# A joined opening, W_o's quarters in four places, and the norm of every attention tile moved to ScalarE

## The chip, the cores and the metric

One core of one Trainium2 chip runs the whole program in one launch. Its engines are PE (TensorE), ACT (ScalarE), DVE (VectorE), POOL (GpSimd) and SP (SyncE, which here only issues transfers). The metric is device time in microseconds of that core; lower is better.

## The reference, cut to what matters

One layer of a diffusion trunk over 2048 latent tokens and 256 context tokens, width 1024, 16 heads of 64 in 4 groups, all in float32.

```python
mod = silu(c) @ ada_w + ada_b                    # shift1, scale1, gate1, shift2, scale2, gate2
u, uc = x * (1 + scale1) + shift1, ctx * (1 + scale1c) + shift1c
q, k, v = split(u @ w_qkv); rope(q), rope(k)     # context: k and v of uc @ w_qkv, no rope
o = softmax([q k_ctx, q k_window, sink]) [v_ctx, v_window]     # windows of 3 x 128 keys
x1 = layer_norm(alpha * x + gate1 * (o @ w_o), ln1_g, ln1_b)
t = x1 * (1 + scale2) + shift2
aff = softmax(t @ router)                        # 16 experts, each takes its best 256 tokens
y = expert_ffn(t, top_k(aff)); out = layer_norm(alpha * x1 + gate2 * y, ln2_g, ln2_b)
```

## The kernel before

The program is a row of blocks, each with one instruction stream per engine, with a barrier of all engines between two blocks: `modulation`, `projection`, `attention`, `choice` and `experts`. Within a block the engines meet by semaphores only, and each engine takes its stream strictly in the order written. A float32 product is made of three matmuls (hi x hi, hi x lo, lo x hi), so every operand is split: ACT copies it into the high half, and DVE or POOL subtracts that from the source for the low half.

`modulation` (lines 88 to 167) loads the first 2048 columns of `ada_w` in four pieces of 2 MB into a ring of three, on SP's queue, and sums them on PE (L152). In the meantime ACT's queue brings `w_qkv` in six pieces of 1 MB (`w_raw`, L130), ACT and DVE split them (L138, L161), and ACT's queue brings the tables cos and sin (L143). The sum, two rows of 2048, is stored to `scratch["mod"]` (L123).

`projection` (lines 172 to 555) reads the four parts back as rows broadcast to 128 partitions (`mod_rows`, L285), adds 1 to the scales (L413), and then goes over 18 tiles of 128 tokens, the two of context first. Each step s is a pipeline over three tiles. POOL scales and shifts tile s + 1 in place (`modulate`, L332 and L334). PE projects tile s - 1 in up to three blocks of 512 columns (L508), transposes tile s into `ps_x` (`turn_x`, L494), and transposes heads of tile s - 2 (`turn_heads`, L521). ACT and DVE split `ps_x` into `u_hi` (L399) and `u_lo` (L482), DVE rotates, ACT and DVE split q and k (`split_hi` L365 and L366, `split_lo` L419 and L421), ACT moves the turned heads out (`move`, L381), SP stores them. One piece of the remaining 4096 columns of `ada_w` is summed per tile, too. At the beginning ACT's queue issues four stores of zeros, the pads at both ends of k and v (L357, L359).

`attention` (lines 560 to 1205) runs over tiles i and in each over four head groups g. The order within a group is written out by hand for each engine in `ORDER`, `ORDER_ACT`, `ORDER_DVE` and `ORDER_POOL`. The letters that matter here, with the lines of the instructions, are: S scores on PE, M their maximum on DVE (L977), E the exponentials on ACT (L867), I the inverse of their sum on DVE (L984), N on POOL the division of the four heads (`normalise`, L776), T transposes on PE (L1129), H and V their high half on ACT and low half on DVE (`pt_hi` L874, `pt_lo` L991), P and L the products with v on PE (L1142, L1145), A, J, C the joining and splitting of o, O the product with W_o on PE (L1157), G and D gate and residual on DVE. Group g of tile i makes the scores of that group, and transposes and products of the group two places earlier. The output tile two places back gets its variance on DVE (N, L1039 and L1041), its reciprocal root and norm on POOL (Z, L794 and L799), the token row on POOL (T, L808 and L810) and the residual row on POOL (R, L816 and L818). The tile three places back gets its router logits, whose softmax ends with F on DVE: the reciprocal L1011 and `aff` L1013. For the last tile the shift is made by DVE (L1047), the norm by ACT (L911) and the token row by DVE (L1054, L1056).

W_o comes in four quarters of 1 MB through one buffer: at the head of group g of tile 0 ACT issues quarter g once the quarter before it is split (L845), at the end of that group ACT makes the high half (L850), and at the head of the next body step of POOL the low half is made (L769).

```python
                wait(act, wo_hi_done, n)
                wait(act, wo_lo_done, n)
                act.dma_start(wo_raw[:], ...[:, :, n * WOC:(n + 1) * WOC]).then_inc(wo_loaded, 16)
```

`choice` and `experts` follow: top 256 of each expert, gather, three matrix products with streamed weights (L1890, L1255, L1258), and scatter.

Of the kernel before, what the change touches and what calls it, by code (L numbers as in the profile page):

```python
# [29 lines left out]
P = 128  # L30
# [57 lines left out]
def modulation(nc, d, io, scratch, const, wqkv_hi, wqkv_lo):  # L88


    NCH = 2 * d.D // BANK
    RING = 3
    WC = BANK // 2
    ada = io["ada_w"][0].rearrange("(p k) n -> p k n", k=d.KD)
    wq = io["attn_w_qkv"][0].rearrange("(k p) n -> p k n", p=P)
    c_act = const["c_act"]
    with ExitStack() as ctx:
        sb = lambda n, s, t=F32: ctx.enter_context(nc.sbuf_tensor(n, s, t))
        sem = lambda n: ctx.enter_context(nc.semaphore(n))
        c_in = sb("c_in", [P, 2, d.KD])  # L100
        ada_raw = [sb(f"ada_raw{b}", [P, d.KD, BANK]) for b in range(RING)]
        bias = sb("bias", [2, 2 * d.D])
        mod = sb("mod", [2, 2 * d.D])
        w_raw = [sb(f"w_raw{b}", [P, d.KD, WC]) for b in range(2)]
        ps = [ctx.enter_context(nc.psum_tensor(f"mod_ps{n}", [P, BANK], F32)) for n in range(NCH)]
        c_loaded, c_ready, bias_loaded = sem("c_loaded"), sem("c_ready"), sem("bias_loaded")
        ada_loaded = [sem(f"ada_loaded{n}") for n in range(NCH)]
        mod_summed, mod_ready, mod_stored = sem("mod_summed"), sem("mod_ready"), sem("mod_stored")
        w_loaded = [sem(f"w_loaded{b}") for b in range(2)]
        tables_loaded = sem("tables_loaded")  # L110
        w_hi_done, w_lo_done = sem("w_hi_done"), sem("w_lo_done")
        block = ctx.enter_context(nc.Block())

        @block.sync
        def _(sp):
            sp.dma_start(c_in[:, 0, :], io["c"][0].rearrange("(p k) -> p k", k=d.KD)).then_inc(c_loaded, 16)
            sp.dma_start(c_in[:, 1, :], io["c_ctx"].rearrange("(p k) -> p k", k=d.KD)).then_inc(c_loaded, 16)
            sp.dma_start(bias[:], io["ada_b"][0:1, 0:2 * d.D].broadcast_to([2, 2 * d.D])).then_inc(bias_loaded, 16)
            for n in range(NCH):
                wait(sp, mod_summed, n - RING + 1)  # L120
                sp.dma_start(ada_raw[n % RING][:], ada[:, :, n * BANK:(n + 1) * BANK]).then_inc(ada_loaded[n], 16)
            sp.wait_ge(mod_ready, NCH)
            sp.dma_start(scratch["mod"][:, 0:2 * d.D], mod[:]).then_inc(mod_stored, 16)  # L123
            sp.wait_ge(mod_stored, 16)

        @block.scalar
        def _(act):
            def load(n):
                wait(act, w_lo_done, n - 1)
                act.dma_start(w_raw[n % 2][:], wq[:, :, n * WC:(n + 1) * WC]).then_inc(w_loaded[n % 2], 16)  # L130

            load(0)
            load(1)
            act.wait_ge(c_loaded, 32)
            act.activation(c_act[:], c_in[:], ACT.Silu).then_inc(c_ready, 1)
            for n in range(d.QKV // WC):
                act.wait_ge(w_loaded[n % 2], 16 * (n // 2 + 1))
                act.activation(wqkv_hi[:, :, n * WC:(n + 1) * WC], w_raw[n % 2][:], ACT.Copy).then_inc(w_hi_done, 1)  # L138
                if n + 2 < d.QKV // WC:
                    load(n + 2)  # L140
                if n == 1:
                    for table in ("cos", "sin"):
                        act.dma_start(const[table][:], io[table].rearrange("(t p) h -> p t h", p=P)).then_inc(tables_loaded, 16)  # L143
            act.wait_ge(tables_loaded, 32)

        @block.tensor
        def _(pe):
            pe.wait_ge(c_ready, 1)
            for n in range(NCH):
                pe.wait_ge(ada_loaded[n], 16)  # L150
                for k in range(d.KD):
                    last = pe.matmul(ps[n][0:2, :], c_act[:, :, k], ada_raw[n % RING][:, k, :], start=(k == 0), stop=(k == d.KD - 1))  # L152
                last.then_inc(mod_summed, 1)

        @block.vector
        def _(dve):
            dve.wait_ge(bias_loaded, 16)
            for n in range(d.QKV // WC):
                dve.wait_ge(w_hi_done, n + 1)
                cols = slice(n * WC, (n + 1) * WC)  # L160
                dve.tensor_tensor(wqkv_lo[:, :, cols], w_raw[n % 2][:], wqkv_hi[:, :, cols].bitcast(F32),  # L161
                                  ALU.subtract).then_inc(w_lo_done, 1)
                if n >= 2:
                    m = n - 2
                    dve.wait_ge(mod_summed, m + 1)
                    cols = slice(m * BANK, (m + 1) * BANK)
                    dve.tensor_tensor(mod[:, cols], ps[m][0:2, :], bias[:, cols], ALU.add).then_inc(mod_ready, 1)

# [1815 lines left out]
```

## Time and profile before

| what | value |
|---|---|
| three runs, median (lowest to highest) | 3595.61 us (3594.16 to 3597.11) |
| the profiled execution | 3597.35 us |
| its span, first to last instruction | 3595.6 us |
| PE busy | 3364.2 us (94%) |
| DVE, ACT, POOL busy | 58%, 42%, 25% |
| mean granted TensorE clock | 0.969 |

A time of an instruction is counted from the span's start. A line name as L508 is the line in the kernel. An engine's idle time matters only where PE, busy 94% of the span, stands too. A name with q, as ACTq, is that engine's queue of issued transfers. The granted clock is 1.00 at 2.4 GHz and 0.50 at 1.2 GHz.

### The profile page before, as it was taken

The page shows a single profiled execution, that of the slowest core. Times are in us where ns is not written, and L with a number is a line of the kernel's source. Part 1 is how long each engine was busy: PE and PEld are TensorE (multiplying, and loading weights), DVE is VectorE, ACT ScalarE, POOL GpSimd, SP SyncE. Part 2 cuts the span into 40 slices and gives each one's busy share as a digit, 9 for nine tenths or more (in the row PEclk, how much of TensorE's full clock was granted, in tenths as well). Part 3 has the DMA queues.
Part 4 walks back from the last instruction along what each step waited for, and adds up shares of the span by engine and source line. Part 5 has one row for each costly group of instructions (what it writes and reads, how often), then busy time and mean ns, then how long its engine had stood idle before and what let it go on. Part 6 is the DMA issues. An engine that isn't in the chain of part 4 may idle for free.

```text
span 3595.6 us, 48323 instructions
## 1 busy us (share of the span) xinstructions
PE 3364.2 (94%) x17056; PEld 2718.3 (76%) x17056; DVE 2068.0 (58%) x2360; ACT 1518.7 (42%) x1889; POOL 884.3 (25%) x704
## 2 busy tenths in 40 slices
PE   4999849999999839999999999999999999999997
PEld 1888637777777628888888888888888888888785
DVE  2555437777777655555555555555555455555666
ACT  1222246666666514333444344343443443343443
POOL 1334135666666610000000000000000000000556
PEclk8999869999999959999999999999999999999998
DMA  7355433333333235656656556556566566566773
GB/s 241 119 178 164 162 110 98 101 111 97 109 111 105 84 130 183 199 178 209 199 198 200 188 196 210 182 205 198 186 210 204 173 207 210 187 207 200 251 270 136
DMA packets 340684, 620.66 MB, mean 173 GB/s; under 512 B 18276, under 2 KB 104324, under 8 KB 338564
## 3 DMA queue, kind: packets, MB, share of 16 engines
q1 hardware_dynamic: 313640, 569.69, 46.7%
q0 software_dynamic: 10080, 36.97, 4.4%
q10 hardware_dynamic: 16896, 13.11, 1.2%
q8 instruction: 41, 0.67, 0.1%
q14 instruction: 27, 0.22, 0.0%
HBM read 545.64 MB, written 74.09 MB: 172 GB/s over the span
## 4 chain that ended last, share of the span: by engine, by line
PE 58%; DVE 2%; POOL 1%; ACT 1%; issue 1%; DMA 0%; POOLq 0%; DVEq 0%; ACTq 0%
PE ps_a L1890 28%; PE ps_b L1890 28%; PE ps_et L1831 2%; DVE w_lo L1258 1%; POOL rstd L1587 0%; PE ps_i L1821 0%; ACT w_hi L1255 0%; DVE stats L1718 0%; DMA xg<-tok_scr,index 0%; POOL tile L1593 0%; DMA spare<-res_scr,index_near 0%; POOL tile L1591 0%; POOL spare L1591 0%; POOL spare L1593 0%; DVE y L1741 0%
## 5 line engine op out<-in xcount | busy, mean ns | idle before, releaser
L1258 DVE TENSOR_TENSOR w_lo<-raw,w_hi 128x2048 fp32r<-128x2048 f32 x384 | 896.7, 2335 | 972.6 <-ACT w_hi L1255 972.6
L1255 ACT ACTIVATE w_hi<-raw 128x2048 fp32r<-128x2048 f32 x384 | 735.6, 1916 | 1277.7 <-PE ps_a L1890 678.2
L1659 POOL DMA_INDIRECT res_scr<-y,index_out x30 | 67.0, 2234 | 1603.9 <-DVE y L1712 1484.7
L1890 PE MATMUL ps_b<-w_hi,xt_hi 128*128 128x512 f32 x1024 | 402.7, 393 | 0.0
L1890 PE MATMUL ps_a<-w_hi,xt_hi 128*128 128x512 f32 x1024 | 400.5, 391 | 0.0
L1890 PE MATMUL ps_b<-w_hi,xt_lo 128*128 128x512 f32 x1024 | 399.4, 390 | 0.0
L1890 PE MATMUL ps_b<-w_lo,xt_hi 128*128 128x512 f32 x1024 | 399.2, 390 | 0.0
L1890 PE MATMUL ps_a<-w_hi,xt_lo 128*128 128x512 f32 x1024 | 399.1, 390 | 0.0
L1890 PE MATMUL ps_a<-w_lo,xt_hi 128*128 128x512 f32 x1024 | 398.6, 389 | 0.0
L991 DVE TENSOR_TENSOR pt_lo<-ps_pt,pt_hi 128x512 fp32r<-128x512 f32 x320 | 217.6, 685 | 125.6 <-ACT pt_hi L874 124.4
L867 ACT ACTIVATE prob<-ps_s,neg_max 128x641 f32<-128x641 f32 x256 | 203.0, 794 | 125.8 <-DVE neg_max L977 119.5
L874 ACT ACTIVATE pt_hi<-ps_pt 128x512 fp32r<-128x512 f32 x320 | 188.9, 596 | 155.6 <-PE ps_pt L1129 129.9
L776 POOL TENSOR_SCALAR prob<-prob,inv 128x641 f32<-128x641 f32 x256 | 202.7, 816 | 119.1 <-DVE inv L984 119.1
L977 DVE TENSOR_REDUCE neg_max<-ps_s 128x1 f32<-128x641 f32 x256 | 206.0, 815 | 42.1 <-PE ps_s L1107 40.9
L1890 PEld LDWEIGHTS ps_a<-w_hi,xt_lo 128*128 128x128 f32 x1024 | 192.4, 188 | 40.5
L1890 PEld LDWEIGHTS ps_b<-w_hi,xt_lo 128*128 128x128 f32 x1024 | 192.2, 188 | 40.4
L1890 PEld LDWEIGHTS ps_a<-w_lo,xt_hi 128*128 128x128 f32 x1024 | 192.4, 188 | 39.8
L1890 PEld LDWEIGHTS ps_a<-w_hi,xt_hi 128*128 128x128 f32 x1024 | 192.5, 188 | 39.7
L1890 PEld LDWEIGHTS ps_b<-w_lo,xt_hi 128*128 128x128 f32 x1024 | 192.4, 188 | 39.0
L1890 PEld LDWEIGHTS ps_b<-w_hi,xt_hi 128*128 128x128 f32 x1024 | 192.4, 188 | 38.9
L1129 PE MATMUL ps_pt<-ident,prob 128*128 128x128 f32 x1280 | 189.0, 277 | 33.1 <-POOL prob L776 30.5
L1890 PE MATMUL ps_a<-w_hi,ht_hi 128*128 128x512 f32 x512 | 205.9, 402 | 0.0
(239 smaller groups left out, 6348.2 us busy)
## 6 DMA issues: line engine op xcount, KB each, us to landing
raw<-in_moe_w SPq DMA_DIRECT2D x192, 2048.0 KB, 8.0
k_in<-kt_scr SPq DMA_DIRECT2D x64, 384.0 KB, 4.1
ada_raw<-in_ada_w SPq DMA_DIRECT2D x16, 1024.0 KB
qt_scr<-qt_out SPq DMA_DIRECT2D x16, 1024.0 KB, 4.6
q_in<-qt_scr SPq DMA_DIRECT2D x64, 256.0 KB, 3.6
v_in<-v_scr SPq DMA_DIRECT2D x64, 192.0 KB, 3.5
ada_raw<-in_ada_w SPq DMA_DIRECT2D x4, 2048.0 KB, 17.5
x_in<-in_x SPq DMA_DIRECT2D x16, 512.0 KB, 5.7
```

The costliest lines, as they stand in the source:

```text
L776: last = pool.tensor_scalar(prob[g][:, h, :], prob[g][:, h, :], inv[g][:, h:h + 1], 1.0, ALU.mult, ALU.mult)
L867: act.activation(prob[g][:, h, :], ps_s[h % 2][:, W0:C1 + 1], ACT.Exp, bias=neg_max[g % 2][:, h:h + 1], accum_out=total[g][:, h:h + 1]).th ...
L874: act.activation(pt_hi[(KB * g + j) % 2][:], ps_t[BANK_OF[place]][:], ACT.Copy).then_inc(pt_hi_done, 1)
L977: dve.tensor_reduce(neg_max[g % 2][:, h:h + 1], ps_s[h % 2][:, W0:C1 + 1], AX_X, ALU.max, negate=True).then_inc(maxed, 1)
L991: dve.tensor_tensor(pt_lo[b][:], ps_t[BANK_OF[place]][:], pt_hi[b][:].bitcast(F32), ALU.subtract).then_inc(pt_lo_done, 1)
L1129: last = pe.transpose(ps_t[BANK_OF[place]][:, h, :], prob[g][:, h, j * P:(j + 1) * P], const["ident"][:])
L1255: eng.activation(self.w_hi[b][:], src, ACT.Copy).then_inc(self.w_hi_done, 1)
L1258: eng.tensor_tensor(self.w_lo[b][:], src, self.w_hi[b][:].bitcast(F32), ALU.subtract).then_inc(self.w_lo_done, 1)
L1659: pool.indirect_dma_start(scratch["res"], bass.IndirectOffsetOnAxis(ap=index_out[s][:], axis=0), y[:, s, :], None, compute_op=ALU.add).the ...
L1831: last = pe.transpose(bank[:, k, s * P:(s + 1) * P], source(s, k), const["ident"][:])
L1890: last = pe.matmul(acc[:, s, :], x[:, k0 + k, rows], w[b][:, k, :], start=(first and k == 0 and i == 0), stop=(stop and k == KH - 1 and i ...
```

## The change

There are three parts in it.

**The join.** `modulation` is gone as a block; its work stands at the head of `projection`. All fourteen pieces (eight of `ada_w` with 256 columns, a0 to a7, and six of `w_qkv`, w0 to w5) are 1 MB each and go through SP's queue into a ring of six places that share their memory with tensors used later. The two summed rows are no longer stored and read back as broadcast rows: PE turns them into columns `mod_t`. The tiles are now transposed as they are, and ACT applies scale and shift, one 128x128 block at a time, when it reads `ps_x`. POOL's `modulate` is gone. The conversions of w_qkv stand between the first steps of ACT and DVE. The pads are stored by ACT at the loop's end, from a tile of zeros.

**W_o.** The four quarters have places of their own, in `prob[2]`, `prob[3]`, `z_and_t` and `r_and_tt`, and are loaded at once. A quarter's exponentials of groups 2 and 3 of tile 0 wait until the low half in the same memory is made. POOL's `split_wo` moves from the head to the end of a group. The rows of ln1 are read a second time instead of kept in z and t_out.

**The norm.** For every tile POOL makes only `rstd`; DVE makes the shift -mean * rstd (S in group 1 of `ORDER_DVE`), ACT applies z * rstd + shift (N in group 1 of `ORDER_ACT`). DVE's F keeps only the reciprocal, and ACT makes `aff` (F in group 2). The last tile has buffers of its own (`z_end`, `t_end`, `r_end`), its gate no longer waits for the residual of the tile before, and its residual row is made by DVE.

Beside these, `xt_hi`, `xt_lo`, `ht_hi` and `ht_lo` of the experts are allocated one scope further out.

```diff
+    SEQ = [("a", 0), ("a", 1), ("a", 2), ("w", 0), ("a", 3), ("a", 4), ("a", 5), ("w", 1), ("a", 6), ("a", 7)]
+    SEQ += [("w", m) for m in range(2, NW)]
+    HOME = list(range(ES)) + list(range(ES - 1)) + list(range(len(SEQ) - 2 * ES + 1))
...
+            for i, (kind, n) in enumerate(SEQ):
+                if i >= ES:
+                    earlier, m = SEQ[i - 1 - HOME[:i][::-1].index(HOME[i])]
+                    sp.wait_ge(first_summed if earlier == "a" else w_lo_done, m + 1)
+                sp.dma_start(ring[HOME[i]], (ada if kind == "a" else wq)[:, :, cols]).then_inc(early_loaded[HOME[i]], 16)
+                if (kind, n) == ("a", 0):
+                    load(0, 0)
+                if (kind, n) == ("a", 7):
+                    sp.wait_ge(first_summed, SEQ[ES - 1][1] + 1)
+                    load(1, 1)
+                if (kind, n) == ("w", 2):
+                    load(2, 0)
+            for table in ("cos", "sin"):
+                sp.dma_start(const[table][:], io[table].rearrange("(t p) h -> p t h", p=P)).then_inc(tables_loaded, 16)
...
-                pool.tensor_tensor(x_in[b][:], x_in[b][:], rows[:, r, :], ALU.mult).then_inc(scaled, 1)
-                pool.wait_ge(scaled, s + 1)
-                pool.tensor_tensor(x_in[b][:], x_in[b][:], rows[:, r + 1, :], ALU.add).then_inc(modulated, 1)
...
+                    for k in range(d.KD):
+                        last = act.activation(u_all[:, k, :], ps_x[:, k, :], ACT.Identity, scale=mod_t[:, 0, k, st:st + 1],
+                                              bias=mod_t[:, 1, k, st:st + 1])
+                    last.then_inc(u_done, 1)
...
-                    act.activation(u_hi[b][:], ps_x[:], ACT.Copy).then_inc(u_hi_done, 1)
+                    act.activation(u_hi[b][:], u_all, ACT.Copy).then_inc(u_hi_done, 1)
+                    if isinstance(s, int) and s <= 1:
+                        convert_hi(s + 2)
...
+                if isinstance(s, int) and s == 1:
+                    convert_hi(4)
+                    convert_hi(5)
+                if isinstance(s, int) and s == S1:
+                    store_pads()
+            convert_hi(0)
+            convert_hi(1)
             run(act, step)
...
+                if isinstance(s, int) and s == 1:
+                    for m in range(3, NW):
+                        convert_lo(m)
             run(dve, step)
...
+            pe.wait_ge(c_ready, 1)
+            for n in range(NA):
+                sum_first(n)
+                if n == 1:
+                    turn_x(0, 0)
+                if n > 0:
+                    turn_first(n - 1)
+            turn_first(NA - 1)
             run(pe, step)
...
-        ORDER_ACT = (words("A0 H0 E0 C0 H1 H2 E1 H3 H4 E2 X0 X1 E3"),
-                     words("A0 H0 H1 E0 H2 M0 E1 H3 E2 H4 E3 C0 Z0"),
-                     words("A0 H0 H1 E0 C0 E1 H2 H3 H4 E2 E3"),
+                     words("A0 H0 H1 E0 N0 H2 M0 E1 H3 E2 H4 E3 C0 Z0"),
+                     words("A0 H0 H1 E0 C0 E1 H2 H3 H4 F0 E2 E3"),
...
-                     words("J0 V0 M0 V1 I0 M1 V2 M2 V3 M3 V4 Z0"),
+                     words("J0 V0 S0 M0 V1 I0 M1 V2 M2 V3 M3 V4 Z0"),
...
-                pool.tensor_scalar(z[:], z[:], mean_var[:, 0:1], rstd[:], ALU.subtract, ALU.mult).then_inc(n_done, 1)
...
-                wait(act, wo_hi_done, n)
-                wait(act, wo_lo_done, n)
-                act.dma_start(wo_raw[:], io["attn_w_o"][0].rearrange("(k p) n -> p k n", p=P)
+                act.dma_start(wo_raw[n], io["attn_w_o"][0].rearrange("(k p) n -> p k n", p=P)
...
-                act.wait_ge(wo_loaded, 16 * (n + 1))
+                act.wait_ge(wo_loaded[n // 2], 32)
...
+                    if isinstance(i, int) and i == 0 and g >= 2:
+                        act.wait_ge(wo_lo_done, g - 1)
...
+            def affinities(t):
+                act.wait_ge(lg_inverted, t + 1)
+                apart(act, const["carried"])
+                act.activation(aff[:, bass.ds(t, 1), :].rearrange("p t e -> p (t e)"), lg_exp[:], ACT.Copy,
+                               scale=lg_inv[:]).then_inc(aff_done, 1)
...
+            def norm_tile(t):
+                act.wait_ge(shift_done, t + 1)
+                apart(act, const["carried"])
+                z_t = z_end if is_last(t) else z
+                act.activation(z_t, z_t, ACT.Identity, scale=rstd[:], bias=shift_z[:]).then_inc(n_done, 1)
...
+            def norm_shift(t):
+                dve.wait_ge(rstd_done, t + 1)
                 apart(dve, const["carried"])
                 dve.scalar_tensor_tensor(out=shift_z[:], in0=mean_var[:, 0:1], scalar=-1.0, in1=rstd[:],
-                                         op0=ALU.mult, op1=ALU.mult).then_inc(n_done, 1)
+                                         op0=ALU.mult, op1=ALU.mult).then_inc(shift_done, 1)
```

## Rows read from the trace of the kernel before

**Rows 1.** Busy time by stage: PE, PEld, DVE, ACT, POOL; clock, DMA share, GB/s.

```profile
0.00:97.60 97.60, 47.81 (x145) 20.41 (x146) 25.20 (x19) 17.42 (x14) 20.27 (x17) 0.84 0.72 237
97.60:440.00 342.40, 332.94 (x1696) 273.19 (x1695) 190.51 (x354) 96.98 (x164) 120.27 (x79) 0.99 0.47 152
640.00:1206.00 566.00, 543.51 (x3456) 431.00 (x3454) 424.24 (x706) 359.25 (x779) 348.80 (x312) 1.00 0.35 105
1500.00:2500.00 1000.00, 999.83 (x4762) 821.79 (x4761) 535.92 (x348) 400.97 (x290) 55.68 (x47) 1.00 0.60 199
```

**Rows 2.** Timeline of the opening: start us, us, engine, line, operation, idle before.

```profile
33.64 13.89 PE L152 MATMUL mod_ps<-ada_raw,c_act 128*2 128x512 f32 x32 [0.52 <-DMA ada_raw<-in_ada_w]
...
77.23 1.22 DVE L482 TENSOR_TENSOR u_lo<-ps_x,u_hi 128x1024 fp32r<-128x1024 f32 x1 [7.96 <-ACT u_hi L399]
...
80.52 0.78 PE L508 MATMUL ps_q<-wqkv_hi,u_hi 128*128 128x512 f32 x1
...
97.34 0.48 PE L508 MATMUL ps_q<-wqkv_hi,u_hi 128*128 128x512 f32 x1
```

**Rows 3.** ACT's DMA queue from 47 to 50 us: packets, MB, share.

```profile
q10 hardware_dynamic: 992, 1.01, 98.4%
```

**Rows 4.** ACT's groups by shape, 97 to 1289 us: busy, mean ns, idle before.

```profile
L399 ACT ACTIVATE u_hi<-ps_x 128x1024 fp32r<-128x1024 f32 x15 | 15.4, 1026 | 63.8 <-PE ps_x L494 63.8
...
L390 ACT ACTIVATE v_split<-ps_q 128x256 fp32r<-128x256 f32 x16 | 6.1, 384 | 91.9 <-DVE rot_b L438 91.9
...
L911 ACT ACTIVATE z<-z,shift_z,rstd 128x1024 f32<-128x1024 f32 x1 | 1.2, 1239 | 2.2 <-DVE shift_z L1047 2.2
```

**Rows 5.** Timeline: the later pads' issues, and the last split_hi.

```profile
60.49 3.06 ACTq L357 DMA_DIRECT2D kt_scr<-qt_out  x1
...
63.58 4.39 ACTq L359 DMA_DIRECT2D v_scr<-qt_out  x1
...
425.81 1.07 ACT L365 ACTIVATE q_split<-rot_a 128x1024 fp32r<-128x1024 f32 x1
```

**Rows 6.** Timeline of attention's opening.

```profile
461.74 4.50 POOL L769 TENSOR_TENSOR wo_lo<-wo_raw,wo_hi 128x2048 fp32r<-128x2048 f32 x1 [19.62 <-ACT wo_hi L850]
...
483.06 1.12 PE L1129 MATMUL ps_pt<-ident,prob 128*128 128x128 f32 x4 [12.31 <-POOL prob L776]
...
549.35 1.09 ACT L874 ACTIVATE pt_hi<-ps_pt 128x512 fp32r<-128x512 f32 x2
```

**Rows 7.** The tile wo_raw, 440 to 530 us: its four loads.

```profile
DMA to landing us min/median/max: 5.1/5.2/14.1
```

**Rows 8.** PE's waits from 640 to 1206 us: total, times, longest.

```profile
PE ps_o L1145 <- DVE pt_lo L991: 22.0, 24, 1.7
```

**Rows 9.** The line of aff, 640 to 1206 us: ns minimum, median, maximum.

```profile
L1013 DVE TENSOR_SCALAR aff<-lg_exp,lg_inv x12: 2326/2330/2480, 645.5 to 1166.5; 128x16 f32 x11, 128x16 f32<-128x16 f32 x1
```

**Rows 10.** Timelines of POOL, DVE and PE in group 2 of one tile.

```profile
740.08 2.42 POOL L816 TENSOR_TENSOR r_out<-z,row_rg 128x1024 f32<-128x1024 f32 x1
...
740.20 2.33 DVE L1013 TENSOR_SCALAR aff<-lg_exp,lg_inv 128x16 f32 x1 [0.17 <-DVE lg_inv L1011]
...
744.64 0.51 PE L1145 MATMUL ps_o<-pt_lo,v_ctx 128*128 128x512 f32 x1 [1.63 <-DVE pt_lo L991]
```

**Rows 11.** Timelines of POOL and ACT in group 1 of the next tile.

```profile
769.08 0.57 POOL L794 TENSOR_TENSOR rstd<-var_eps,minus_half 128x1 f32<-128x1 f32 x1 [5.18 <-DVE var_eps L1041]
...
773.63 3.16 POOL L776 TENSOR_SCALAR prob<-prob,inv 128x641 f32<-128x641 f32 x4
...
773.97 0.60 ACT L874 ACTIVATE pt_hi<-ps_pt 128x512 fp32r<-128x512 f32 x1 [1.37 <-PE ps_pt L1129]
```

**Rows 12.** Timelines of PE and DVE in the tail of attention.

```profile
1257.83 0.80 PE L1157 MATMUL ps_y<-wo_hi,o_hi 128*128 128x512 f32 x1 [3.88 <-DVE z L1024]
...
1274.85 2.82 DVE L1054 TENSOR_TENSOR t_out<-z,row_tg 128x512 f32<-128x512 f32 x1
...
1277.70 0.69 DVE L1056 TENSOR_TENSOR t_out<-t_out,row_tb 128x512 f32<-128x512 f32 x1
```

More of the change, by code:

```diff
@@ L83, in copies @@
     return ap.unsqueeze(dim).broadcast_to(shape[:dim] + [n] + shape[dim:])
[L88 to L167, printed above, removed]
@@ L197, in projection @@
         sem = lambda n: ctx.enter_context(nc.semaphore(n))
-        rows = sb("mod_rows", [P, 4, d.D])
-        x_in = [sb(f"x_in{b}", [P, d.D]) for b in range(2)]
+        pair = sb("u_and_x", [P, 2, d.D])
+        u_all = pair[:, 0, :].rearrange("p (k n) -> p k n", k=d.KD)
+        x_in = [sb("x_in0", [P, d.D])[:], pair[:, 1, :]]
         u_hi = [sb(f"u_hi{b}", [P, d.KD, P], F32R) for b in range(2)]
@@ L488, in _, with turn_first, sum_first @@
         def _(pe):
+            def turn_first(n):
+                pe.wait_ge(first_ready, n + 1)
+                for h in range(2):
+                    k = 2 * (n % (NA // 2)) + h
+                    cols = slice(first_cols(n).start + h * P, first_cols(n).start + (h + 1) * P)
+                    last = pe.transpose(ps_t[n // (NA // 2)][:, 0, 2 * k:2 * k + 2], mod[:, cols], const["ident"][0:2, 0:2])
+                last.then_inc(first_turned, 1)
+            def sum_first(n):
+                i = AT["a", n]
+                pe.wait_ge(early_loaded[HOME[i]], landed(i))
+                wait(pe, first_ready, n - 1)
+                for k in range(d.KD):
+                    last = pe.matmul(ps_q[0:2, n % 2 * BANK:n % 2 * BANK + EC], c_act[:, :, k], ring[HOME[i]][:, k, :],
+                                     start=(k == 0), stop=(k == d.KD - 1))
+                last.then_inc(first_summed, 1)
             def turn_x(s, b):
-                pe.wait_ge(modulated, s + 1)
-                wait(pe, u_lo_done, s)
+                pe.wait_ge(x_loaded[b], 16 * ((s - b) // 2 + 1) if isinstance(s, int) else
+                           16 * (S0 // 2 + 1) + 8 * (s - S0 - b))
+                wait(pe, u_done, s)
                 for k in range(d.KD):
@@ L636, in attention, with is_last @@
         block = ctx.enter_context(nc.Block())
+        def is_last(t):
+            return isinstance(t, int) and t == LAST
         def run(eng, body):
@@ L1077, in body @@
                             variance(i - 2)
+                        if what == "S" and tile(i - 2) and not is_last(i - 2):
+                            norm_shift(i - 2)
                         if what == "Z" and tile(i - 3):
```

286 lines of the change are left out of this document (173 added, 113 removed).

## The prediction

> **What bounds the kernel now.** I read the busy time by stage first [rows 1]. Four stages matter: the opening up to 97.6 us, the projection's loop to 440, attention to 1289, and the experts behind it. In the projection PE is busy 332.9 of 342.4 us and in the experts 999.8 of 1000: work on the other engines is free there as long as it is on time, and the expert stage, which the change doesn't touch, should only start earlier. In attention's middle PE is busy 543.5 of 566 us, so 22.5 us are to be had. The opening has PE busy 47.8 of 97.6 us with a mean granted clock of 0.84: there time lies open. Then I read the timeline at each seam.
>
> **The joined opening.** Before, the first useful projection matmul starts at 80.52 and the first latent tile's at 97.34 [rows 2]. Between the sums and these lie a store of mod, a barrier, a reload as broadcast rows and two GpSimd passes per tile. After, I build the time from the pieces.
> - A piece is 1.05 MB in 1 KB runs; one queue alone moved 1.01 MB in a stretch of 3.0 us [rows 3]. The first is asked for at about 3.6 and lands near 9.5 (an estimate), later ones every 3 us or more.
> - The sums: 32 instructions of 512 columns took 13.89 us warm [rows 2], 0.434 each; 128 of 256 columns are 27.8 us. The first 4 us run at the lower clock, as before (+2.2), the first x tile's transposes cost 1, and the order of the pieces (w1 ahead of a6) leaves a gap of about 2.5. End: 9.5 + 33.5 = 43.0. The ring's waits are met by then: a7 waits for w0's low half, which I put at 26.
> - Adding the bias, turning the last piece and forming mod_t: 1.4, so 44.4.
> - The new eight ScalarE steps per tile, 128x128 out of PSUM with pointer scale and bias, are not in the trace. The nearest: 128x256 takes 0.384, and pointers cost 1.239 against 1.026 for 1024 columns [rows 4]. Column slope taken off, that is 0.28 + 0.19, less about 0.1 of overlap: 0.36 each, 2.9 in all. Bounds: 8 x 0.2 = 1.6 and 8 x 0.6 = 4.8. The Trainium skill ("ScalarE: Activation LUTs", What ACT_TABLE_LOAD costs) gives 280 ns + 0.833 ns per column with 93 ns of overlap: 2.4, which would make the start 0.5 earlier.
> - Then u_hi 1.03 [rows 4] and u_lo 1.22 [rows 2]: project(0) starts at 49.5, 31 earlier than 80.52.
> - That isn't kept in full. VectorE now converts w3, w4 and w5 (2.3 each, as two-SBUF-input work of its size) between v_lo of tile 0 and k_lo of tile 0. project(0) takes 6.4 (to 55.9), rotation and v 1.2, three conversions 6.9, k_lo 0.7: 64.7. PE's k transposes and project(1) stand behind that: 65.3, then 7.4 (cold at first) and 0.6: the first latent projection starts at 73.3 against 97.34. Gain 24. Bounds 17 (DMA at three quarters of its rate, clock falling back in the gaps) and 30 (conversions hidden).
>
> In the loop ScalarE gains 2.9 us per tile and GpSimd loses two passes, under a PE that is always busy [rows 1]. The new steps come between turn_x and the k moves, which PE wants back some 6.5 us later; they take 2.9 + 1.03 + 1.1 = 5.0. Cost 0, and if that slack of 1.5 were gone, about 1 us a tile, 16 in all.
>
> **The pads at the projection's end.** Four stores now go out on ScalarE's queue ahead of split_hi(17), which before ran at 425.81 with ScalarE busy up to it [rows 5]. At the start the third and fourth issue held the queue 3.06 and 4.39 us. There the SDMA traffic of the rows was in front; here nearly nothing is. I take 3 us, all on the path (split_hi, the last transposes, the last q store). Bounds 1.5 and 9.
>
> **W_o in four places.** Before, one buffer makes each quarter a round: load, ScalarE hi, GpSimd lo (4.50, [rows 6]) and only then the next load. The first landed after 14.1 us, the others after about 5 [rows 7]. PE starts group 2 of tile 0 at 483.06, and group 2 of tile 1 is reached at 549.35 [rows 6]: 66 us for four groups that last 11.8 each in steady state (566 us over 12 tiles). After, all four loads are issued at once, behind both q/k loads. New costs: the first half-pair is waited for together; and four loads of 1024 runs on one queue will hold the queue as the pads did [rows 5], so that group 0's exps wait behind the issue. I put the last issue at 460 and both first quarters at 463. Then: exps to 466.5, hi 468.4, lo 472.9, normalise 3.16 [rows 11] to 476, PE group 2 at 476.2 rather than 483.06. From there the loads are in, the exps of groups 2 and 3 need only the lower halves 0 and 1 (473 and 481), and four groups at 11.8 reach tile 1's group 2 at 523. Gain 26. Bounds: 16 (issue held until the rows have landed, or SP's reload of ln1 rows late) and 32 (no hold). scale_rows moves one group later at equal cost.
>
> **The attention loop.** PE's one wait in 12 tiles is for pt_lo: 22.0 us, 24 times, 1.7 at most [rows 8]. In the tile shown, VectorE's aff, 128x16, takes 2.33 us from 740.20; GpSimd's r_out pass runs from 740.08 to 742.50 and ends with it. Two max reductions and the pt_lo queue behind it, and PE waits 1.63 at 744.64 [rows 10]. aff has this length in all 12 tiles of the window [rows 9], and one more follows in tile 15's pass. The change moves it to ScalarE (under 0.3) and leaves VectorE a 0.15 reciprocal. After it V4 would be done 2.2 earlier, 0.6 before PE wants it. So 13 x 1.63 = 21.2 comes free.
>
> The norm: GpSimd's pass over z goes, ScalarE gets 1.24 per tile (the last tile's form, [rows 4]). It stands in group 1 between E0 and H2, where ScalarE idled 1.37 before H2 at 773.97 [rows 11]. VectorE's shift adds 0.15 ahead of M0. The slot is just full: 0 to 0.3 late per tile; I take 0.13, leaving 19.5. Bounds: 0 (all given back as waits for H2, V2) and 22.
>
> Here a rule speaks against the change. The shift is a VectorE operation with two SBUF inputs, on a queue shared by V, M and J work. In the trace such an operation stood behind GpSimd in the last tile: t_out took 2.82 where its like took 0.69 [rows 12]. By the Trainium skill ("SBUF — State Buffer", section SBUF: two separate sides) such an instruction and a GpSimd one that reads SBUF exclude each other. The rows show when: GpSimd is idle 5.18 before rstd, and with its z pass gone it is idle behind rstd until inv comes, which VectorE makes after the shift [rows 11]. So the sum takes no hold; the case is a rival.
>
> **The tail.** The last gate no longer waits for r_out of tile 14: PE's wait of 3.88 [rows 12] shrinks to about 0.9 (-3.0), and without it the clock stays up for the 13 matmuls that ran at 0.43 pitch instead of 0.23 (-2.6; I take 3.0 with handoffs). The last t_out is free of GpSimd (2.7 and 2.8 become 0.69 each: -4.2), but r_end, 2 x 1.2 plus handoff, now stands on VectorE ahead of the lg_max that PE's last transposes wait for (+2.7). Together -7.5, bounds -4 and -10.
>
> **Sum:** -24 + 3 - 26 - 19.5 - 7.5 = -74. The profiled execution took 3597.35 (span 3595.6 and 1.75 around it): 3523.3. It lay 1.7 over the median of 3595.61, so I predict 3522.
>
> **Rivals.**
> 1. *The loop keeps nothing.* The freed 1.6 us return as waits for ScalarE, whose order is fixed and now holds the norm. For: the slot is full. Against: ScalarE is busy 359 of 566 us. 3522 + 19.5 = 3541. Chance 0.13.
> 2. *The W_o opening is held by its own issue or by SP's rows.* For: the issues in rows 5. Gain 14 rather than 26: 3534. Chance 0.11.
> 3. *More of everything* (conversions hidden, no hold of issue, pads cheap): 3522 - 6 - 6 - 1.5 - 4 = 3504. Chance 0.09.
> 4. *The shift is held by GpSimd.* A group's normalise of 3.16 in 14 tiles, with ScalarE's norm and H2 behind: +44, 3566. Chance 0.03.
> 5. *Slower than before.* ScalarE's norm waits for VectorE's shift, which waits for GpSimd's rstd. Were rstd late, all three in-order queues would stand, and PE with them. It decides from 74 / 14 = 5.3 us per tile on; GpSimd waits 5.18 for var_eps today, so it would have to be over 10 later. At 6 us a tile: 3606. Chance 0.03.
>
> The forecast has 0.61, with its own range 3510 to 3534. The range 3506 to 3543 takes in rivals 1 and 2 in the main and half of 3. 0.2% of this time is 7 us, about what a measurement of this kernel can tell from no change. Faster 0.96, within it 0.01, slower 0.03.
>
> **What would show it.** The first projection matmul at about 49.5, the latent one near 73; three conversions of VectorE ahead of PE's second k transposes. The pads' issue time on ScalarE's queue before the last split_hi. PE in group 2 of tile 0 some 36 us after attention's first instruction (43 before). Loop period 47.4 before, 45.9 after, no VectorE aff, and no wait over 0.5 for pt_lo. In the tail no GpSimd pass beside the last t_out. Wrong would make it: a wait of PE for pt_hi in group 1, a shift of over 1 us, an opening ruled by DMA instead of by PE's sums, or a lower granted clock there.

## The result, and the profile after

The kernel after takes 3504.57 us (median, 3504.19 to 3506.62); the kernel before took 3595.94 beside it. The ratio is 0.9747 with a 95% interval of 0.9731 to 0.9764. I had predicted 3522 with a range from 3506 to 3543: the sign was right, the size was not, and the result lies outside the range. The profiled execution has a span of 3502.2 us against 3595.6.

To see where the 93.4 us come from I followed one instruction per seam through both traces and took the difference of its start, the lead.

| seam (instruction) | before | after | lead | this stage gave | predicted |
|---|---|---|---|---|---|
| first latent projection matmul | 97.34 | 74.78 | 22.6 | 22.6 | 24 |
| attention's first transfer (sink) | 439.80 | 421.05 | 18.75 | -3.8 | -3 |
| first load of x, in tile 1's step | 547.61 | 503.77 | 43.8 | 25.1 | 26 |
| last load of x | 1238.17 | 1169.08 | 69.1 | 25.3 | 19.5 |
| first expert weights asked for | 1289.18 | 1212.54 | 76.6 | 7.5 | 7.5 |
| end of the span | 3595.6 | 3502.2 | 93.4 | **16.8** | **0** |

Four of the six terms are within 1.5 us. The loop gave 5.8 us more, and the stages behind attention, which I had at zero, gave 16.8. Runs whose expert stage is the same code at the same addresses differ by up to 3.8 us from the first expert weights to the end (2288.1 us in e11, 2291.9 in e8), so the 16.8 is good to a few us.

The busy time of four stages after (PE, PEld, DVE, ACT, POOL; clock, DMA share, GB/s), which answers to [rows 1]:

```profile
0.00:75.00 75.00, 52.68 (x225) 28.58 (x226) 22.51 (x24) 25.70 (x38) 1.11 (x9) 0.89 0.83 259
75.00:421.00 346.00, 332.89 (x1697) 273.09 (x1695) 190.69 (x354) 141.03 (x284) 53.64 (x48) 0.98 0.48 155
594.00:1139.00 545.00, 542.12 (x3473) 433.14 (x3472) 398.40 (x709) 373.73 (x806) 305.57 (x301) 1.00 0.37 110
1400.00:2400.00 1000.00, 998.71 (x4789) 827.35 (x4789) 539.33 (x349) 402.65 (x288) 55.99 (x46) 1.00 0.61 200
```

The last row is the trap. PE is busy 998.7 of 1000 us, as it was before, and so the stage looks the same. But it holds 4789 matmuls where the row of before holds 4762. A busy share says that no gap was seen between instructions, not how many of them went by.

**The opening.** PE's timeline, and VectorE's, which answer to [rows 2]:

```profile
50.40 0.79 PE L537 MATMUL ps_q<-wqkv_hi,u_hi 128*128 128x512 f32 x1 [0.41 <-DVE u_lo L484]
...
57.52 1.04 PE L521 MATMUL ps_x<-ident,x_in 128*128 128x128 f32 x8
66.37 1.09 PE L550 MATMUL ps_t<-ident,late 128*128 128x128 f32 x4 [7.81 <-DVE late L421]
...
74.78 0.48 PE L537 MATMUL ps_q<-wqkv_hi,u_hi 128*128 128x512 f32 x1
```

```profile
58.94 6.68 DVE L397 TENSOR_TENSOR wqkv_lo<-first_ring,wqkv_hi 128x2048 fp32r<-128x2048 f32 x3
65.54 0.68 DVE L421 TENSOR_TENSOR late<-rot_a,late 128x512 fp32r<-128x512 f32 x1
```

project(0) starts at 50.40 (49.5 predicted). PE then stands 7.81 us for tile 0's k_lo, which is queued on VectorE behind three conversions, as forecast. The eight new ScalarE steps of a tile take 2.91 us, 0.364 each, where I had put 2.9. The prediction's other estimate, 2.4, counted one pointer operand only. By the Trainium skill ("ScalarE: Activation LUTs", What ACT_TABLE_LOAD costs) an ACTIVATE with immediate scale and bias takes 186 ns + 0.833 ns per column, each pointer operand adds 93, and neighbours overlap by 93. Scale and bias are both pointers here, which makes an estimate of 3.1 us; the measured 2.91 decides.

**Pads and W_o.** The issues on ScalarE's queue, which answer to [rows 5, 7]:

```profile
402.23 0.67 ACTq L321 DMA_DIRECT2D kt_scr<-zero  x1
402.93 0.68 ACTq L323 DMA_DIRECT2D v_scr<-zero  x1
403.64 1.27 ACTq L321 DMA_DIRECT2D kt_scr<-zero  x1
404.94 2.14 ACTq L323 DMA_DIRECT2D v_scr<-zero  x1
...
428.99 1.04 ACTq L897 DMA_DIRECT2D prob<-in_attn_w_o  x2
430.06 5.90 ACTq L897 DMA_DIRECT2D z_and_t<-in_attn_w_o  x1
435.99 4.04 ACTq L897 DMA_DIRECT2D r_and_tt<-in_attn_w_o  x1
```

The third and fourth quarter hold ScalarE for 9.9 us with their issue alone; PE begins group 2 of tile 0 at 457.83 (483.06 before), 36.8 us after attention's first transfer.

**The loop.** PE's waits over 12 tiles (total, times, longest; [rows 8] before), then GpSimd's and ScalarE's timeline of one tile ([rows 10] before):

```profile
PE ps_o L1215 <- DVE pt_lo L1052: 2.4, 12, 0.2
```

```profile
737.47 2.42 POOL L870 TENSOR_TENSOR r_and_tt<-z_and_t,row_rg 128x1024 f32<-128x1024 f32 x1
```

```profile
722.57 1.23 ACT L968 ACTIVATE z_and_t<-z_and_t,shift_z,rstd 128x1024 f32<-128x1024 f32 x1
738.16 0.30 ACT L961 ACTIVATE aff<-lg_exp,lg_inv 128x16 f32 x1
```

aff still runs while GpSimd's pass does, but on ScalarE and in 0.30 us. The tile's period fell from 47.37 to 45.46 us.

**The experts.** One expert's matmuls that read ht and write ps_a, by form, over 137 us (busy us, mean ns), before and then after. Where the form reads xt, both kernels have 389 to 393 ns.

```profile
L1890 PE MATMUL ps_a<-w_hi,ht_hi 128*128 128x512 f32 x32 | 12.8, 401 | 0.0
L1890 PE MATMUL ps_a<-w_hi,ht_lo 128*128 128x512 f32 x32 | 12.7, 396 | 0.0
L1890 PE MATMUL ps_a<-w_lo,ht_hi 128*128 128x512 f32 x32 | 12.7, 395 | 0.0
```

```profile
L1958 PE MATMUL ps_a<-w_hi,ht_hi 128*128 128x512 f32 x32 | 12.6, 395 | 0.0
L1958 PE MATMUL ps_a<-w_hi,ht_lo 128*128 128x512 f32 x32 | 12.5, 390 | 0.0
L1958 PE MATMUL ps_a<-w_lo,ht_hi 128*128 128x512 f32 x32 | 12.5, 389 | 0.0
```

And GpSimd's scatter of two successive experts, the mark by which an expert is timed, before and after:

```profile
1635.36 1.61 POOL L1659 DMA_INDIRECT res_scr<-y,index_out  x1 [114.19 <-DVE y L1712]
1773.81 1.61 POOL L1659 DMA_INDIRECT res_scr<-y,index_out  x1 [114.23 <-DVE y L1712]
```

```profile
1556.55 1.62 POOL L1727 DMA_INDIRECT res_scr<-y,index_out  x1 [113.19 <-DVE y L1780]
1693.99 1.61 POOL L1727 DMA_INDIRECT res_scr<-y,index_out  x1 [113.22 <-DVE y L1780]
```

An expert takes 137.44 us instead of 138.45. From start to start, a matmul that reads ht took 0.233 us before and takes 0.227 after (matmuls overlap, so this pitch is shorter than the duration). The distance between these marks is about 1.0 us shorter for thirteen experts in a row (the last one varies by over a microsecond from run to run); 1.01 in each of 16 experts would be 16.2 of the 16.8. The instructions are the same. One thing in the diff touches them: xt_hi, xt_lo, ht_hi and ht_lo are now allocated right behind the weights' tiles, ahead of the tables, so that all addresses behind them moved.

### The profile page after: what moved, and what is told of

Same layout as the page of the kernel before. It is cut to its first block, busy times and chain, and to the rows that moved or that the text cites. A ratio compares the mean times of both kernels' runs of the same rounds, so it can differ in the third digit from the quotient of the medians.

```text
span 3502.2 us, 48634 instructions
## 1 busy us (share of the span) xinstructions
PE 3338.7 (95%) x17136; PEld 2719.6 (78%) x17136; DVE 2030.1 (58%) x2366; ACT 1586.8 (45%) x2062; POOL 741.1 (21%) x651
## 4 chain that ended last, share of the span: by engine, by line
PE 57%; DVE 2%; issue 2%; ACT 1%; POOL 1%; DMA 0%; POOLq 0%; ACTq 0%; DVEq 0%
PE ps_b L1958 28%; PE ps_a L1958 26%; PE ps_et L1899 2%; ACT w_hi L1326 1%; DVE w_lo L1329 1%; DVE hid L1839 1%; POOL rstd L1655 0%; PE ps_i L1889 0%; DVE stats L1786 0%; DMA xg<-tok_scr,index 0%; POOL tile L1661 0%; DMA spare<-res_scr,index_near 0%; POOL tile L1659 0%; POOL spare L1659 0%; POOL spare L1661 0%
## 5 line engine op out<-in xcount | busy, mean ns | idle before, releaser
L1958 PE MATMUL ps_b<-w_hi,ht_hi 128*128 128x512 f32 x512 | 200.6, 392 | 1.8 <-DVE w_lo L1329 1.8
```

The costliest lines, as they stand in the source:

```text
L1958: last = pe.matmul(acc[:, s, :], x[:, k0 + k, rows], w[b][:, k, :], start=(first and k == 0 and i == 0), stop=(stop and k == KH - 1 and i ...
```

## The experiments

### Is it the place of the tiles?

The first two start from the kernel before, the next two from the kernel after. Addresses below are bytes in a partition, read from the built programs and given modulo 256: the expert weights lie at 224 in both kernels, xt too, and ht at 0 before and at 224 after. A tile is called in step when this number equals that of the weights.

e1_rows_moved:
```
-        xt_hi = sb("xt_hi", ...); xt_lo = ...; ht_hi = ...; ht_lo = ...
+            turned_rows = [...]   # behind ExpertWeights, as in the kernel after
```


> The kernel before with one edit: the four tiles of turned rows (xt_hi, xt_lo, ht_hi, ht_lo) are allocated where the kernel after has them. Theory Place (the expert stage is faster because of where these tiles lie): the 192 matmuls per expert that read ht pitch at 0.227 us instead of 0.234, an expert takes 137.4 us instead of 138.4, and the kernel about 16 us less than before, 3580. Rival Carried (the expert stage is faster because of something the earlier stages leave behind, such as transfers out of the way or a warmer chip): no change, 3596, an expert stays at 138.4.

Measured 3579.44 us, ratio 0.9952 (0.9936 to 0.9969), an expert 137.44. Place, not Carried.

e2_pad_ht:
```
+        pad = sb("pad", [P, 8])
         ht_hi = sb("ht_hi", [P, HF, d.CAP], F32R)
```


> The kernel before with 32 bytes per partition left free ahead of ht_hi. By the built programs' addresses the expert weights and xt start 32 bytes past a multiple of 64, ht_hi and ht_lo on a multiple of 64; in the kernel after all of them start 32 past one. Theory Phase (a matmul is slower when the stationary tile and the moving tile lie on different 32-byte halves of 64): the same gain as in the kernel with the tiles moved, an expert 137.4 us, total about 3580. Rival Height (ht lies too high in the partition, at 163584 and 179968 of it): 32 bytes change nothing, 3596. Rival Phase of 128 (the tiles must agree to 128 bytes; here ht would be 32 past and the weights 96 past a multiple of 128): no change either.

3596.44, ratio 1.0001 (0.9991 to 1.001), an expert 138.48: no change. My theory of 64 bytes fell here; height, and a longer period, were left. The period is not longer than 256, by the kernels at hand: counted modulo 512, xt stands 256 bytes from the weights in the kernel before and 0 in the kernel after (worked out from ht_hi's address in the expectation above and the sizes of the tiles), and it pitches at 0.227 in both.

e3_pad_all:
```
+            pad = moe.enter_context(nc.sbuf_tensor("pad", [P, 8], F32))
             turned_rows = [...]
```


> The kernel after with 32 bytes left free ahead of all four tiles of turned rows, so that xt and ht start on a multiple of 64 and the weights 32 past one. Theory Phase: all 576 matmuls of an expert pitch at 0.233 instead of 0.227, 0.0067 x 576 = 3.8 us per expert, 16 experts: about 56 to 61 us slower than the kernel after, 3563. Rival Height: no change, 3504.6. If only ht can suffer (its place in the order of work and not its address): plus 16, 3521.

3553.02, 48.5 us slower than the kernel after, an expert 140.74. Height is out, as the tiles moved by 32 bytes only, and xt suffers as ht does. All matmuls now pitch at 0.233; the expectation missed by 8 us, because part of the loss is hidden where other work stands between the matmuls: the first 24 that read ht pitch at 233.4 ns instead of 226.7, and yet the transposes behind them start 5.79 us after their first one in both kernels. The scatters, 140.74 us apart:

```profile
1565.54 1.62 POOL L1727 DMA_INDIRECT res_scr<-y,index_out  x1 [115.87 <-DVE y L1780]
1706.28 1.61 POOL L1727 DMA_INDIRECT res_scr<-y,index_out  x1 [115.88 <-DVE y L1780]
```

e4_base:
```
+        base = sb("base", [P, 8])
         const = {"ident": sb("ident", [P, P]), ...
```


> The kernel after with 32 bytes left free ahead of every tile of the whole program: xt and ht lie at the same addresses as in the kernel before this one of the set (multiple of 64), but the weights lie on a multiple of 64 too. Theory Phase as a relation between the two operands: no change against after, 3504.6. Rival Phase as an absolute rule (a stationary tile on a multiple of 64 is slow wherever the weights lie): over 56 us slower, and attention and projection slower as well.

3502.95, an expert 137.44. xt and ht lie at the very addresses of e3, and the 48.5 us are gone, because the weights moved along. What counts is how the operands' addresses stand to each other.

### Which distances, and which operand?

e5_phase_128_192 and e6_phase_96_160 put free bytes ahead of xt_hi and ht_hi of the kernel after:
```
+            for name, n, free in (("xt_hi", d.KD, 128), ("xt_lo", d.KD, 0), ("ht_hi", stream.HF, 64), ...
```


> The kernel after with xt lying 128 bytes and ht 192 bytes further on than the weights, counted modulo 256 (a map of which distances are slow; 0 is fast by the kernels after and with the rows moved, 32 is slow by the kernel before, 64 by the one with 32 bytes ahead of ht alone). Read from the profile, matmul pitch: theory Period 256 (only equality modulo 256 is fast): both stages at 0.233, an expert 140.7 us. Theory Period 128: xt at 0.227 and ht at 0.233, an expert 138.4. Theory Odd thirties (only distances that are an odd multiple of 32, and 64, are slow): both fast, 137.4.

> The same map with xt at a distance of 96 and ht at 160 bytes. Period 256 and Period 128 both expect 0.233 in both stages, an expert at 140.7 us and about 3553 in all.

One execution each: 3540.51 with an expert of 139.8 to 140.1, and 3558.66 with 141.12. With e2 and e3 this is the map of distances by pitch, each from a run of 24 or 48 matmuls without another instruction between: 0: 226.7 ns; 32: 233.3; 64: 232.9; 96: 234.4; 128: 233.3; 160: 233.3; 192: 228.8. Of the distances tried only 0 reaches 226.7, and 192 costs a third of the rest. 128 is slow, so the period is not shorter than 256 either. Its equal cost everywhere does not stand. 224 was not tried.

e9_w_lo_32 and e13_x_lo_32 put one half alone out of step:
```
+        sb("pad_a", [P, 8])
         self.w_lo = [sb(f"w_lo{b}", [P, self.KH, BANK], F32R) for b in range(self.RING)]
+        sb("pad_b", [P, 56])
```
```
+            for name, n, free in (("xt_hi", d.KD, 0), ("xt_lo", d.KD, 32), ("ht_hi", stream.HF, 224), ("ht_lo", stream.HF, 32)):
```


> The kernel after with the low halves of the expert weights alone (w_lo) moved 32 bytes out of step; w_hi, xt and ht stay in step with one another. Theory Pair (what counts is the distance between the stationary and the moving tile of the same matmul): only the third of the matmuls that reads w_lo is slower, the mean pitch is 0.2289 instead of 0.2267 and an expert takes 138.6 us instead of 137.4. Rival Weights as a whole, or something else that lay differently in the kernel with everything shifted: either no change, 137.4, or all matmuls at 0.233, 140.7.

> The kernel after with the low halves of the turned rows alone (xt_lo, ht_lo) 32 bytes out of step; xt_hi, ht_hi and both halves of the weights stay in step. Theory Any: one operand out of step among those of neighbouring matmuls costs the full amount, as with w_lo: pitch 0.233, an expert 140.4 to 140.7 us, about 3546 to 3553. Theory Pair: a third of the matmuls pays, 0.2289, 138.6 us. Theory Moving only (what hurts is that neighbouring matmuls stream tiles of different steps, which a stationary tile alone doesn't bring): 137.4 us, no change; but this would not explain the kernel before.

3546.15 with an expert of 140.39, and 3552.85 with 140.76, again one execution each. Pair falls: a third of the matmuls out of step costs as much as all of them, or nearly (41.6 and 48.3 us, against 48.5 in e3). The forms of e13 (busy us, mean ns), of which only the last reads the tile that is out of step:

```profile
L1958 PE MATMUL ps_a<-w_hi,xt_hi 128*128 128x512 f32 x60 | 23.8, 397 | 0.0
L1958 PE MATMUL ps_a<-w_lo,xt_hi 128*128 128x512 f32 x59 | 23.6, 400 | 0.0
L1958 PE MATMUL ps_a<-w_hi,xt_lo 128*128 128x512 f32 x59 | 23.0, 390 | 0.0
```

The other two pay. From start to start, the step that ends where the matmul with xt_lo starts takes 238.5 ns, the next one 228.7 and the third, whose tiles are all in step, 232.6. The weight load of one matmul goes on while the one before it streams, so the two could meet there; but I have no rule for neighbours that explains e9 and e13 together, and the mechanism stays open.

e14_u_32: the projection's stationary tiles.
```
+        sb("pad_a", [P, 8])
         u_hi = ...; u_lo = ...
+        sb("pad_b", [P, 56])
```


> The kernel after with u_hi and u_lo, the stationary tiles of the projection, 32 bytes out of step with wqkv. Theory: the rule is one of the addresses and not of the expert stage. 16 latent tiles of 72 matmuls and 2 of 24 pitch at 0.233 instead of 0.227: 1200 x 0.0067 = 8 us, 3512.6, all of it between the first latent projection and the pads. Rival: the rule belongs to the expert stage (its ring of weights, its traffic), no change, 3504.6.

3511.01, ratio 0.9763 (0.9748 to 0.9779): 6.4 more than after. Attention's first transfer comes at 427.72 instead of 421.05, 6.7 later (6.2 of it behind the first latent projection matmul), and nothing is lost behind it. The rule isn't one of the expert stage.

e7_ident: does it hold for transposes?
```
+        sb("pad_a", [P, 24])
         const = {"ident": ...}
+        sb("pad_b", [P, 40])
-        prob = [sb(f"prob{g}", [P, HG, KEYS + 1]) for g in range(G)]
+        wide = [sb(f"prob{g}", [P, HG, 704]) for g in range(G)]
+        prob = [w[:, :, 0:KEYS + 1] for w in wide]
...
+        xg = sb("xg", [P, NS, d.D + 64])[:, :, 0:d.D + d.E]
```


> The kernel after with the identity matrix, every tile that is transposed (prob with its rows widened from 641 to 704 numbers, tokens, gathered rows, hid) set 224 bytes past a multiple of 256, as the projection's operands lie; before the edit the identity lay at 128 and prob's rows at steps of 4 bytes. Theory Phase holds for transposes too: those in bursts of eight fall from 98.7 ns to about 89, 48 in an expert and some 90 in an attention tile, 7 and 6 us in all, 3491. Rival: a transpose moves only 128 columns and is limited by its weight load, where the phase does nothing: 3504.6, unchanged.

3504.97, ratio 0.9743 (0.9726 to 0.9759), an expert 137.36, eight transposes 0.79 us as before. The rival holds: 128 columns lose nothing.

### Is the loop's gain one instruction?

e10_aff_dve, on the kernel after:
```
-                        if what == "F" and tile(t):
-                            affinities(t)
...
+                dve.wait_ge(lg_inverted, t + 1)
+                dve.tensor_scalar(aff[...], lg_exp[:], lg_inv[:], None, ALU.mult).then_inc(aff_done, 1)
```


> The kernel after with aff made by VectorE again, one instruction of two inputs in SBUF per tile; norm stays on ScalarE. Theory Held (the loop's gain is this one instruction, which stands behind GpSimd's r_out pass): it takes 2.33 us again, PE waits 1.9 us per tile for pt_lo, the loop's period returns from 45.46 to 47.4, total 3504.6 + 25 = 3530. Rival: without the norm pass GpSimd's r_out pass runs at another time, aff takes its own length of under 0.2 us and nothing is lost: 3505; the gain then came from the norm.

3530.75, ratio 0.9823 (0.9808 to 0.9838), 26.2 more than after. GpSimd's timeline, VectorE's, and PE's waits from 640 to 1140 us:

```profile
743.82 2.40 POOL L870 TENSOR_TENSOR r_and_tt<-z_and_t,row_rg 128x1024 f32<-128x1024 f32 x1
```

```profile
743.93 2.31 DVE L1072 TENSOR_SCALAR aff<-lg_exp,lg_inv 128x16 f32 x1 [0.17 <-DVE lg_inv L1070]
```

```profile
PE ps_o L1215 <- DVE pt_lo L1050: 20.1, 22, 1.6
```

aff starts 0.11 behind r_out's first pass and ends with it, as before the change. The Trainium skill ("SBUF — State Buffer", section SBUF: two separate sides) says that a VectorE instruction in a 2-port perf mode, or with two SBUF inputs while GpSimd reads SBUF, and a GpSimd one exclude each other, and that the one behind fully blocks. This trace agrees: 2.31 us here, and 0.23 in the kernel before at 1279.11, where GpSimd stood idle. The first weights are asked for 25.3 us later than in after, as much as the loop had given, and the loop's period is 47.37 again. So the norm's move is neither gain nor loss in time.

### What the new waits cost

e8_k_first:
```
                 if isinstance(s, int) and s == 1:
+                    split_hi(0)
                     convert_hi(4)
...
                 if isinstance(s, int) and s == 1:
+                    split_lo(0)
                     for m in range(3, NW):
```


> The kernel after with tile 0's k split (ScalarE high half, VectorE low half) put ahead of the last weight conversions. My theory of the opening: the k transposes and project(1) stand behind three conversions of VectorE (6.68 us), so the k transposes come at about 60.5 instead of 66.37, and the first latent projection is then held by the last conversion and starts near 68 instead of 74.78: 6 to 7 us less in all, 3498. Rival: the work behind only waits again, for u of tile 2 or for the conversions in full, and under 2 us are left: 3503.

3497.67, ratio 0.9723 (0.9706 to 0.9739), 6.9 less. PE's two marks:

```profile
59.22 0.63 PE L552 MATMUL ps_t<-ident,late 128*128 128x128 f32 x4 [1.39 <-DVE late L422]
67.24 0.50 PE L539 MATMUL ps_q<-wqkv_hi,u_hi 128*128 128x512 f32 x1 [1.46 <-DVE u_lo L485]
```

The wait of 7.81 is down to 1.39, and the first latent projection starts at 67.24 rather than 74.78.

e11_pads_wo:
```
+                if isinstance(s, int) and s == S0 + 1:
+                    store_pads()                       # on SyncE
...
-                        for n in range(G):
+                        for n in range(2):
                             load_wo(n)
...
                         split_wo(g)
+                        if g < 2:
+                            load_wo(2 + g)
```


> The kernel after with two edits at two seams, read apart in the trace. The pads are stored from SyncE's queue in tile 1's step, not from ScalarE's at the end: my theory that they cost 3.8 us there expects attention's first instruction at 417.2 instead of 421.05; rival: the same issue time now holds SyncE's queue and a load or store behind it is late, gain 0. W_o's third and fourth quarter are asked for after group 0's and group 1's exps: my theory that their issue held ScalarE for 9.9 us (two holds of 5.90 and 4.04) expects the first exp of attention some 9 us sooner after attention's start and group 2 of tile 0 about 8 us sooner; rival: the exps then wait for the landing of the rows and the first quarters anyway, gain under 3. Together 3493 by my theories, 3501 by the rivals.

3496.81, ratio 0.973 (0.9715 to 0.9745). Pads: attention's first transfer comes at 416.74, 4.3 sooner, 3.8 of it behind the first latent projection matmul; my theory held. W_o: ScalarE's first exp comes 10.1 us sooner after that transfer (10.2 instead of 20.3), and yet PE's group 2 only 2.1 and the first load of x only 2.2 sooner. ScalarE's timeline shows the new wait:

```profile
432.50 0.19 ACT L917 ACTIVATION_READ_ACCUMULATOR prob<-ps_s,neg_max 128x1 f32 x1
440.66 1.91 ACT L902 ACTIVATE wo_hi<-prob 128x2048 fp32r<-128x2048 f32 x1 [7.97 <-DMA prob<-in_attn_w_o]
```

The exps are done, and the first pair of quarters lands only now, 16 us behind its issue, with the rows and k, q, v in the same traffic. The hold had covered the transfer but for some 2 us: the rival was right.

e12_joined has the edits of e8 and e11 together.


> The three edits together (tile 0's k split ahead of the last conversions, pads from SyncE's queue, W_o's later quarters asked for later), on the kernel after. They stand at three seams one behind the other, so they should add: 6.9 + 3.8 + 8 = 18.7, 3486. Rival: what one seam gives the next takes back, 3495.

3492.98, ratio 0.9716 (0.9703 to 0.9729), 7 us over my theory's 3486, which still counted 8 for W_o. The lead on after is 12.8 us where the expert weights are asked for, of 7.8 + 7.1 = 14.9 that the two gave there alone. W_o's part is the same (2.2); 0.9 is missing at the first latent projection already, which starts at 68.09 instead of 67.24. That much is within what runs with the same opening show: from 74.22 to 76.05 in those with the opening of the kernel after. So they add but for 2 us.

e15_exps_first, on e12:
```
+                    if isinstance(i, int) and i == 0 and g == 1:
+                        load_wo(2)
+                        split_wo(0)
+                        split_wo(1)
+                        load_wo(3)
...
+                    if isinstance(i, int) and i == 0 and g > 0:
+                        split_wo(g - 1)                # GpSimd
```


> The kernel with the three edits joined, and W_o's first two conversions moved behind group 1's exps on ScalarE and behind group 0's and group 1's normalise on GpSimd. My theory: ScalarE's wait of 7.97 us for the first pair's landing then covers group 1's exps and group 0's normalise, group 2 of tile 0 starts its products some 7 us sooner after attention's start: 3493 - 7 = 3486. Rival: group 2's exps, which need the first quarter's buffer, bind all the same and the gain is under 2 us: 3491.

3490.75, ratio 0.9706 (0.9692 to 0.972). That is 2.2 less than e12, which the intervals do not tell apart; in the traces 1.8 us lie between attention's first transfer and the first load of x. It is the size of the rival again. The wait for the landing shrinks to 2.06 us, and PE begins group 2 of tile 0 21.3 us after attention's first transfer instead of 34.7. But nearly all of that is lost again. ScalarE waits 1.94 for the first low half before group 2's exps, as the rival had it, and the last two conversions of GpSimd now stand in the way of group 3:

```profile
462.31 4.58 POOL L829 TENSOR_TENSOR wo_lo<-z_and_t,wo_hi 128x2048 fp32r<-128x2048 f32 x1
466.83 5.54 POOL L829 TENSOR_TENSOR wo_lo<-r_and_tt,wo_hi 128x2048 fp32r<-128x2048 f32 x1
```

PE waits 3.45 for o_sum at 469.56, where its longest such wait in e12 is 0.9. This version has the lowest median of all versions, 13.8 us under the kernel after.

## Why the prediction was right and wrong

- **The expert stage "should only start earlier".** This is the step that failed: 0 forecast, 16.8 measured. I had read the sameness of its instructions and PE's full busy share as proof that nothing could change. e1 alone brings 16.5 of it into the kernel before (3595.94 - 3579.44; 17.8 by the runs beside it). The trace of before had the sign in it: in the same expert the same form of matmul took 390 ns with xt and 396 with ht.
- **The loop's 19.5** was mis-sized; it measured 25.3. The mechanism was right (e10). Two things were too small. I took one wait of 1.63 per tile for 13 tiles, while [rows 8] counted 24 waits in 12 tiles with 22.0 us together, 1.83 a tile; and by the pitch of the matmuls with pt_lo and v_ctx, 498 ns against 259 over 96 of them, they cost 22.9, 1.91 a tile, since the end of a busy matmul is modelled and hides the first part of a wait. And the 0.13 per tile that I gave back for the norm did not come: the shift took 0.148 us with no idle before it.
- **The opening, 24 against 22.6.** project(0) began 0.9 late and took 7.1 us where I had put 6.4: its first matmuls pitched at 0.43, at a granted clock of 0.50 from 50.4 to 53.5. The chain behind it took what I had put on it, 8.7 from there over three conversions to k_lo's end (8.8) and 8.6 to the first latent matmul (8.6).
- **Pads, -3 against -3.8.** The four issues took 4.8 us of ScalarE's queue; e11, which moves them, gave 3.8 there.
- **W_o, 26 against 25.1.** The size was right with a wrong picture behind it. I blamed the issue's hold for the late start; e11 shows that without the hold the landing of the first quarters binds, so that all but some 2 us of the hold lies in its shadow.
- **The tail, 7.5 against 7.5,** and its parts came as well. The wait before the last gate's matmuls fell from 3.88 to 0.78 (3.1 against 3.0), and those behind it kept the full clock: from that wait's end to the end of W_o's matmuls PE took 8.4 us before and 5.6 after (2.8, where I had 3.0 for clock and handoffs). The tokens of the last tile brought 1.8 on balance (4.2 less 2.7 = 1.5 forecast). The first lines after, and then the last logit matmuls before and after:

```profile
1185.63 0.50 PE L1227 MATMUL ps_y<-wo_hi,o_hi 128*128 128x512 f32 x1 [0.78 <-DVE prob L1087]
1185.97 0.39 PE L1227 MATMUL ps_y<-wo_lo,o_hi 128*128 128x512 f32 x1
```

```profile
1281.78 3.57 PE L1177 MATMUL ps_pt<-tt,router 128*16 128x128 f32 x16 [0.88 <-ACT tt L896]
```

```profile
1204.97 3.57 PE L1248 MATMUL ps_pt<-r_and_tt,router 128*16 128x128 f32 x16 [0.88 <-ACT r_and_tt L946]
```

  Both kernels run these last 16 at a granted clock of 0.50, behind a wait of PE of 6.87 before and 5.10 after, so this part neither gained nor lost.
- **The rivals.** Of those written down, 3 (more of everything, 3504) gave the very time, but by luck, for other reasons: conversions weren't hidden, the issue did hold, and the pads weren't cheap. The loop kept its gain, so 1 didn't come. The issue did hold, but W_o still gave 25.1, so 2 didn't either. The shift took 0.15 and was not held, so 4 and 5 didn't come.

## What to carry to other kernels

When a change moves, adds or drops a buffer, list the new addresses of every operand of the matmuls behind it, even in stages that it leaves alone, and compare them modulo 256. Time a stage by the distance of two marks, or by matmuls per microsecond, never by PE's busy share. And before a hold on a queue is taken away, ask what the engine will then wait for: here the transfer whose issue held it.

## What the runs showed of the hardware that was not expected

- A matmul of 512 columns and 128x128 fp32r pitches at 226.7 ns when all operands of the sequence stand alike modulo 256 bytes in the partition, and at 228.8 to 234.4 when one of them does not. That was 48.5 us of 3504.6 (1.4%) with 32 bytes in the expert stage, 6.4 us in the projection, and nothing for transposes of 128 columns. One tile of the weights or of the rows out of step, read by a third of the matmuls, cost as much as all, or nearly (41.6 and 48.3 us). Why is open.
- Four loads of a quarter of W_o on one queue held it 5.90 and 4.04 us at the third and fourth, while asked for one by one some microseconds apart they took 0.38 and 0.37 us of it.
